# First layer norm with norm and modulation joined, and extra pairs' rows turned a pair ahead under nested branches

**Profile.** One profiled execution on the slowest core, in us unless ns is written; L12 is line 12 of the kernel. 1 busy time (PEld: TensorE's weight loads), 2 busy tenths in 40 slices (PEclk: granted clock), 3 DMA queues, 4 the chain that ended last, 5 costly groups with the idle time before them and its releaser, 6 DMA issues.

```text
span 741.5 us, 10794 instructions
## 1 busy us (share of the span) xinstructions
PE 617.3 (83%) x4458; PEld 392.8 (53%) x4458; DVE 327.8 (44%) x592; ACT 135.0 (18%) x356; POOL 103.2 (14%) x144
## 2 busy tenths in 40 slices
PE   3679999899998798999754999888888878878494
PEld 2459999676765564454443655444444444435241
DVE  2463361655524552375675245433333333343248
ACT  1442351334343053011120100000000000000100
POOL 3000000100001202000012233322222222222100
PEclk9979999999998587999955899988999999989797
DMA  8981330003009798501499599999999999996243
GB/s 301 369 220 58 66 114 2 14 1 114 1 3 383 257 384 213 197 29 42 170 364 356 196 408 408 408 405 407 406 408 408 408 400 398 402 399 267 77 187 117
DMA packets 75899, 181.03 MB, mean 244 GB/s; under 512 B 22164, under 2 KB 26108, under 8 KB 75844
## 3 DMA queue, kind: packets, MB, share of 16 engines
q1 hardware_dynamic: 65220, 163.39, 59.5%
q0 software_dynamic: 7936, 14.09, 5.5%
q10 hardware_dynamic: 2688, 2.77, 1.1%
HBM read 176.25 MB, written 14.45 MB: 257 GB/s over the span
## 4 chain that ended last, share of the span: by engine, by line
PE 48%; SPq 25%; DVE 11%; DMA 8%; issue 4%; ACT 3%; DVEq 0%; ACTq 0%; POOLq 0%
SPq L431 24%; PE bank L941 9%; PE bank L1175 7%; PE bank L1279 6%; PE bank L1008 6%; PE bank L1297 3%; DMA ring<-in_moe_w_up_dram 3%; DMA ring<-in_ada_w_dram 2%; PE bank L895 2%; PE bank L990 2%; DMA x_tok<-in_x_sample_dram 2%; PE bank L1138 1%; PE bank L1061 1%; PE bank L1142 1%; PE bank L1032 1%
## 5 line engine op out<-in xcount | busy, mean ns | idle before, releaser
L1279 PE MATMUL bank<-late_w,xT 128*64 128x256 f32 x672 | 88.5, 423 | 19.8 <-DMA late_w<-in_moe_w_up_dram 15.9
L1279 PEld LDWEIGHTS bank<-late_w,xT 128*64 128x64 f32 x672 | 55.1, 152 | 59.3 <-DMA late_w<-in_moe_w_up_dram 26.5
L1279 PE MATMUL bank<-ring,xT 128*64 128x256 f32 x480 | 65.6, 435 | 16.9 <-DMA ring<-in_moe_w_up_dram 15.1
L1759 DVE COPY xT<-bank 128x512 f32<-128x512 f32 x36 | 24.7, 692 | 124.1 <-PE bank L1265 123.7
L1279 PEld LDWEIGHTS bank<-ring,xT 128*64 128x64 f32 x480 | 39.6, 157 | 47.2 <-DMA ring<-in_moe_w_up_dram 23.9
L838 ACT ACTIVATE sgl<-bank 128x128 f32<-128x128 f32 x36 | 10.0, 278 | 250.0 <-PE bank L1279 250.0
L601 POOL DMA_INDIRECT expert_rows<-ye,dsti x36 | 36.6, 1016 | 125.1 <-DVE ye L1778 125.1
L594 POOL DMA_INDIRECT xg<-h_scratch,srci x38 | 38.9, 1025 | 105.7 <-PE bank L1265 94.1
L1775 DVE SCALAR_TENSOR_TENSOR S<-bank,modrt,S 128x512 f32<-128x512 f32 x36 | 27.0, 751 | 37.3 <-PE bank L1297 37.3
L1297 PE MATMUL bank<-late_w,hT 128*64 128x512 f32 x168 | 40.7, 604 | 1.2 <-issue 1.2
L1008 PE MATMUL bank<-ring_r,h_high 128*128 128x512 f32 (+1 forms) x140 | 38.4, 415 | 0.0
(11 more groups left out here) (309 smaller groups left out, 883.3 us busy)
## 6 DMA issues: line engine op xcount, KB each, us to landing
ring<-in_ada_w_dram SPq DMA_DIRECT2D x22, 1024.0 KB, 10.3
late_w<-in_moe_w_gate_dram SPq DMA_DIRECT2D x21, 1024.0 KB, 16.5
late_w<-in_moe_w_up_dram SPq DMA_DIRECT2D x21, 1024.0 KB, 20.1
late_w<-in_moe_w_down_dram SPq DMA_DIRECT2D x21, 1024.0 KB, 19.9
ring<-in_moe_w_down_dram SPq DMA_DIRECT2D x15, 1024.0 KB, 20.1
ring<-in_moe_w_gate_dram SPq DMA_DIRECT2D x15, 1024.0 KB, 16.4
ring<-in_moe_w_up_dram SPq DMA_DIRECT2D x15, 1024.0 KB, 20.2
ring<-in_w_in_dram SPq DMA_DIRECT2D x7, 1024.0 KB, 6.0
```

The source lines that it names most:

```text
L1279: mm = pe.matmul(bank[2 + a][f * C:(f + 1) * C, 0:2 * P], x, w[:, kk, f, :, :], start=(kk == 0), stop=(kk == KD - 1))
```

**Starting point.**

| what | value |
|---|---|
| time, median of 3 runs (lowest to highest) | 745.6 us (738.8 to 747.38) |
| the profiled execution: its own time; its span | 743.77 us; 741.5 us |
| busy: PE (matmul), PEld (weight load), DVE, ACT, POOL | 617.3, 392.8, 327.8, 135.0, 103.2 us |
| chain that ended last, by engine | PE 48%, SPq 25%, DVE 11%, DMA 8%, issue 4%, ACT 3% |
| 426 to 500 us (experts): PE busy, DMA share, GB/s | 68.06 of 74.00 us, 1.03, 407 |
| 380 to 408 us (router): PE busy, DVE busy, DMA share, GB/s | 10.78, 16.91 of 28.00 us, 0.99, 369 |
| 408 to 426 us (first experts): DMA share, GB/s | 0.56, 194 |
| 695 to 703 us: PE busy, DVE busy, DMA share | 0.19, 1.15 of 8.00 us, 0.35 |

**Task.**

```python
x = layer_norm(DEEPNORM_ALPHA * x + gt1 * mix, ln1_g, ln1_b)
h2 = x * (1 + sc2) + sh2
x = layer_norm(DEEPNORM_ALPHA * x + gt2 * hier_moe(h2, ...), ln2_g, ln2_b)

def layer_norm(x, g, b):
    mu = jnp.mean(x, -1, keepdims=True)
    var = jnp.mean(jnp.square(x - mu), -1, keepdims=True)
    return (x - mu) * lax.rsqrt(var + LN_EPS) * g + b
```

**Change tried.** The prefetch of the fifth expert (`e - 2` = 2) waits for another semaphore. On DVE three rows are formed once for the prompt and once for the sample, `mod[1] + (1 + mod[2]) * ln1_b` and `(1 + mod[2]) * ln1_g`, so that the modulated rows come straight from the normalised ones in two passes. The passes that give the layer norm's own output, `x_scale` and `x_shift`, come behind them, and those of the last two tiles later still; the scaling on ScalarE (ACT) follows them. The branches of the extra pairs are nested on all five engines. TensorE turns the rows of the first extra pair ahead of the branches, and those of each next pair inside the pair before; DVE copies them out there too.

```diff
...
@@ -445,7 +445,7 @@
                         sp.wait_ge(*freed([m for m in range(N0) if PLACE[m] == p][-1]))
                 elif e < R:
                     if r == 0:
-                        sp.wait_ge(*((pe_y, NT), (h2_ready, NP), (h2_ready, NT))[e - 2])
+                        sp.wait_ge(*((pe_y, NT), (h2_ready, NP), (x_norm, NT))[e - 2])
                 elif r < 2:
                     sp.wait_ge(pe_gu[k], n)
                 else:
@@ -454,8 +454,9 @@
 
             sp.wait_ge(ov_ready, 1)
             pairs = sp.value_load(ovi[0:1, 0:1], min_val=0, max_val=NOV // 2)
-            for i in range(NOV // 2):
-                with sp.If(pairs > i):
+            with ExitStack() as taken:
+                for i in range(NOV // 2):
+                    taken.enter_context(sp.If(pairs > i))
                     for b in (E + 2 * i, E + 2 * i + 1):
                         k = b % R
                         e = sp.value_load(ovi[0:1, b - E + 1:b - E + 2], min_val=0, max_val=E - 1)
@@ -613,8 +614,9 @@
                     gather(e + 2, e % 2)
                 if e >= 2:
                     scatter(e - 2, e % 2)
-            for i in range(NOV // 2):
-                with pool.If(pairs > i):
+            with ExitStack() as taken:
+                for i in range(NOV // 2):
+                    taken.enter_context(pool.If(pairs > i))
                     for b in (E + 2 * i, E + 2 * i + 1):
                         if b + 2 < NBLK:
                             pool.wait_ge(pe_xe, b + 1)
@@ -815,6 +817,7 @@
             def scale_x(j):
                 r = ROWS[j]
                 x = x_tok[0:r, j, :]
+                act.wait_ge(x_norm, j + 1)
                 act.activation(x, x, ACT.Copy, scale=ALPHA).then_inc(x_al, 1)
 
             evac_gt2(0)
@@ -823,7 +826,7 @@
                     evac_h2(j - 1)
                 if j < NT:
                     rstd(j)
-                if j >= 1:
+                if 1 <= j < NP:
                     scale_x(j - 1)
                 if j == NT:
                     evac_gt2(1)
@@ -831,6 +834,8 @@
             act.wait_ge(r_ex0, 1)
             link(act.activation(rt[:, 0, 0:NT * NG], rt[:, 0, 0:NT * NG], ACT.Exp))
             act.activation(rs[:, 5, :], rs[:, 5, :], ACT.Exp).then_inc(r_ex, 1)
+            scale_x(NP - 1)
+            scale_x(NP)
 
 
             def silu(a, w, used):
@@ -851,8 +856,9 @@
                     evac_hT((e - 1) % 2, e)
             act.wait_ge(ov_ready, 1)
             pairs = act.value_load(ovi[0:1, 0:1], min_val=0, max_val=NOV // 2)
-            for i in range(NOV // 2):
-                with act.If(pairs > i):
+            with ExitStack() as taken:
+                for i in range(NOV // 2):
+                    taken.enter_context(act.If(pairs > i))
                     for b in (E + 2 * i, E + 2 * i + 1):
                         silu(b % 2, None, (pe_gu[b % R], b // R + 1))
                     for b in (E + 2 * i, E + 2 * i + 1):
@@ -1313,15 +1319,20 @@
                     down(b % 2, b % R, 16 * (b // R + 1), b + 1, b - 1 if b >= 2 else None)
             pe.wait_ge(ov_ready, 1)
             pairs = pe.value_load(ovi[0:1, 0:1], min_val=0, max_val=NOV // 2)
-            for i in range(NOV // 2):
-                with pe.If(pairs > i):
-                    for b in (E + 2 * i, E + 2 * i + 1):
-                        turn_x(b % 2, 16 * (b // 2 + 1), b - 1)
+            for b in (E, E + 1):
+                turn_x(b % 2, 16 * (b // 2 + 1), b - 1)
+            pe.wait_ge(xe_ev, E + 2)
+            with ExitStack() as taken:
+                for i in range(NOV // 2):
+                    taken.enter_context(pe.If(pairs > i))
                     for b in (E + 2 * i, E + 2 * i + 1):
                         gate_up(b % 2, b % R, 32 * (b // R + 1), b + 1, b - 1)
                     for b in (E + 2 * i, E + 2 * i + 1):
                         turn_h(b % 2, b + 1, b)
+                        if b + 2 < NBLK:
+                            turn_x(b % 2, 16 * ((b + 2) // 2 + 1), b + 1)
                         down(b % 2, b % R, 16 * (b // R + 1), b + 1, b - 1)
+                    pe.wait_ge(xe_ev, min(E + 2 * i + 4, NBLK))
 
 
             def sum_out(j):
@@ -1590,13 +1601,6 @@
                 link(dve.bn_stats(st[:, 6:12], x[:, 512:D]))
                 dve.bn_aggr(st[:, 12:14], st[:, 0:12]).then_inc(done, 1)
 
-            def ln_finish(x, j, rows):
-                r = ROWS[j]
-                st = stat[0:r, j % 2, :]
-                link(dve.reciprocal(st[:, 13:14], st[:, 13:14]))
-                link(dve.tensor_scalar(x, x, st[:, 12:13], st[:, 13:14], ALU.subtract, ALU.mult))
-                link(dve.tensor_tensor(x, x, rows[0:r, 0, :], ALU.mult))
-
             def logits(j):
                 r = ROWS[j]
                 dve.wait_ge(pe_rt, j + 1)
@@ -1606,8 +1610,6 @@
                 r = ROWS[j]
                 md = modP if j < NP else modS
                 x = x_tok[0:r, j, :]
-                if j == NP:
-                    dve.wait_ge(s_mods, 48)
                 dve.wait_ge(pe_y, j + 1)
                 if j < NP:
                     for half in range(2):
@@ -1622,26 +1624,49 @@
                 link(dve.scalar_tensor_tensor(x, x, ALPHA, ytmp[0:r, :], ALU.mult, ALU.add))
                 ln_stats(x, j, v_ready)
 
+            def joined(md, r):
+                link(dve.scalar_tensor_tensor(ytmp[0:r, :], md[2][0:r, :], 1.0, ln1[0:r, 1, :], ALU.add, ALU.mult))
+                link(dve.tensor_tensor(md[1][0:r, :], md[1][0:r, :], ytmp[0:r, :], ALU.add))
+                link(dve.scalar_tensor_tensor(md[2][0:r, :], md[2][0:r, :], 1.0, ln1[0:r, 0, :], ALU.add, ALU.mult))
+
             def modulated(j):
                 r = ROWS[j]
                 md = modP if j < NP else modS
                 x = x_tok[0:r, j, :]
-                dve.wait_ge(v_ln, j + 1)
+                st = stat[0:r, j % 2, :]
                 if j == 0:
                     dve.wait_ge(s_ln1, 32)
                     dve.wait_ge(s_modb, 32)
-                ln_finish(x, j, ln1)
-                link(dve.tensor_tensor(x, x, ln1[0:r, 1, :], ALU.add))
+                    joined(modP, P)
+                if j == 1:
+                    dve.wait_ge(s_mods, 48)
+                    joined(modS, LS)
+                dve.wait_ge(v_ln, j + 1)
+                link(dve.reciprocal(st[:, 13:14], st[:, 13:14]))
+                link(dve.tensor_scalar(x, x, st[:, 12:13], st[:, 13:14], ALU.subtract, ALU.mult))
                 if j >= 2:
                     dve.wait_ge(h2_st[j % 2], 16 * (j // 2))
                     dve.wait_ge(pe_ht, 2 * (j - 1))
-                link(dve.scalar_tensor_tensor(h2[0:r, j % 2, :], md[2][0:r, :], 1.0, x, ALU.add, ALU.mult))
+                link(dve.tensor_tensor(h2[0:r, j % 2, :], x, md[2][0:r, :], ALU.mult))
                 dve.tensor_tensor(h2[0:r, j % 2, :], h2[0:r, j % 2, :], md[1][0:r, :], ALU.add).then_inc(h2_ready, 1)
+                if j < NP - 1:
+                    x_scale(j)
+                    x_shift(j)
+
+            def x_scale(j):
+                x = x_tok[0:ROWS[j], j, :]
+                link(dve.tensor_tensor(x, x, ln1[0:ROWS[j], 0, :], ALU.mult))
+
+            def x_shift(j):
+                x = x_tok[0:ROWS[j], j, :]
+                dve.tensor_tensor(x, x, ln1[0:ROWS[j], 1, :], ALU.add).then_inc(x_norm, 1)
 
             for j in range(NT + 1):
                 if j < NT:
                     residual(j)
                     modulated(j)
+                else:
+                    x_scale(NP - 1)
                 if j >= 1:
                     logits(j - 1)
 
@@ -1731,11 +1756,14 @@
             dve.tensor_tensor(weight_hot, block01, bcast(wts[:, :, :].rearrange("p k j -> p (k j)").unsqueeze(2), [P, I2, NBLK]),
                               ALU.mult).then_inc(hotw_ready, 1)
 
+            x_shift(NP - 1)
             dve.wait_ge(pe_tbl, 1)
             link(dve.tensor_scalar(ent[:, :], bank[7][:, 0:NBLK], 2.0, halfc[:, 0:1], ALU.mult, ALU.add))
             link(dve.tensor_scalar(second_row, ent[:, :], 2.0 * KSTEP, -2.0 * KSTEP, ALU.is_ge, ALU.mult))
             dve.tensor_tensor(srci[:, :], ent[:, :], second_row, ALU.add).then_inc(tbl_ready, 1)
             link(dve.tensor_copy(dsti[:, :], ent[:, :]))
+            x_scale(NP)
+            x_shift(NP)
             dve.wait_ge(pe_wtb, 1)
             for kind in range(2):
                 dve.tensor_copy(wsl[:, kind, :], bank[5 + kind][:, 0:NBLK]).then_inc(wsl_ready, 1)
@@ -1793,12 +1821,16 @@
                     gated_rows(e - 1, 16 * ((e - 1) // 2) if e >= 3 else None)
             dve.wait_ge(ov_ready, 1)
             pairs = dve.value_load(ovi[0:1, 0:1], min_val=0, max_val=NOV // 2)
-            for i in range(NOV // 2):
-                with dve.If(pairs > i):
-                    for b in (E + 2 * i, E + 2 * i + 1):
-                        evac_x(b % 2, b + 1, gate_up_done(b - 2))
+            for b in (E, E + 1):
```

(9 more changed lines are left out.)

**Estimate beforehand.** The prediction took the weight stream to bound the experts, with TensorE limiting the front's gain. Front 3.2 us, extra pairs even and end 3.5 us sum to 6.7 us, from 745.6 to 738.3 us, range 732 to 745.

**Effect.** Change in run time: -1.1%.

| | before | after |
|---|---|---|
| median (lowest to highest), 4 runs each | 746.49 us (738.8 to 747.49) | 735.69 us (732.51 to 739.15) |
| ratio, with its 95% interval | | 0.9887 [0.9846, 0.9929] |
| profiled execution: its own time; its span | 743.77; 741.5 us | 739.15; 736.8 us |
| idle TensorE before the sums over the residual | 8.80 us | 2.27 us |

The kernel is faster by 1.13%, which of 746.5 us is 8.4 us, with an interval of 5.3 to 11.5 us. The two medians lie further apart, 10.8 us; the ratio on record with its interval is what the text goes by. The whole change was run once more for the experiments, on another occasion with 11 runs of before: 0.9901 [0.9864, 0.9938], 7.4 us.

What follows compares the result with a forecast made beforehand.

Steps and rivals of the forecast that it cites:

- front: First layer norm up to the experts' start: last route 3.6 us earlier, less 0.4 us for the fifth expert's load, 3.2 us.
- the extra pairs: Extra pairs' branches: 1.7 us before the second pair's gate matmuls saved, offset by waits, turns and copies; last scatter even.
- the end: Sums after the extra pairs: one jump replaces six, sums over rows read back start earlier, at most 4.8 us, taken as 3.5.
- The class with the larger chance: Whole kernel's time within 1% of before, chance 0.51, against 0.42 for faster by over 1%.
- TensorE was held to be the limit: Last layer norm tile: DVE's passes give 4.9 us, but TensorE's mod matmuls move only 2.5 us, so the route wins 3.6.
- The late load of the fifth expert: Weight queue: load comes about 18 us later, while the queue is still busy with earlier weights; 0.4 us charged.
- The way to slower: Late fifth expert empties the queue, useless turns and copies hold up the last pair: 755 us; slower by over 1%, 0.07.
- a saved idle time of 1.7 us: Before the second extra pair's gate matmuls: 1.7 us go, against 0.7 before the first branch and turns of 0.4 a pair.
- The bound of 4.8 us: Sums over the rows read back, at the end: the most that their earlier start could win, 4.8 us.
- a colder clock: TensorE's sums at the end: a lower clock cuts the gain from at most 4.8 us to 3.5.

**Why the prediction was right, and where its steps were not.**

The forecast was 738.3 us from 745.6, 1% faster, and 735.69 from 746.49 was measured, ratio 0.9887 [0.9846, 0.9929]. The total held, but partly by luck. The layer norm part ("front") was put at 3.2 us and brought 6.8; the extra pairs were put at nothing and in the traces cost 3.8 of them again; the end was put at 3.5 us and brought 1.6 to 2.2 in the traces of the whole change. The class with the larger chance, within 1%, was not the measured one, 1.13%, though the interval spans the border. The three terms add up to 6.7 us, which from 745.6 gives 738.9; 738.3 lies between that and the 737.1 that the profiled 743.8 would give.

**The main cause is the layer norm part.** Alone it gave 736.02 us, ratio 0.9911 [0.9884, 0.9938], against 0.9887 and 0.9901 for the whole change in two measurements. On the last two tiles of the first layer norm the vector engine is what the other engines wait for, and two of its passes of 1.2 us a tile moved out of that chain into waits of the router. All times that follow are counted from the transposes of the third tile, which stood 0.7 us later in the trace of the whole change. The last tile's rows are ready 5.0 us earlier, the first gather goes out 5.8 us earlier (394.74 for 399.82), the first gate matmuls start 6.8 us earlier (402.57 for 408.62), and the next expert load is issued 6.3 us earlier (408.96 for 414.55). The weight stream carries the gain on: with the layer norm part alone the last scatter comes 6.8 us earlier too.

**The step that failed in the front: TensorE was held to be the limit, at 3.6 us.** The prediction let the last tile's route start only when TensorE's mod matmuls were done, and moved these by 2.5 us. They moved by 4.7 us (their end came at 374.06 instead of 378.07), and the last route starts 5.0 us earlier, the whole of what the vector engine's four passes give. TensorE's durations had been taken over from the trace before, and there it had stood idle for 3.58 us and worked at a granted clock of 0.57, near its lower level of 1.2 GHz. With 1.05 us idle the clock stayed at 1.00, which is 2.4 GHz, and the fourth tile's router matmuls took 1.97 us, not 3.63; the mod matmuls behind them were granted 0.56 and took the same 1.9 us a group as before. The Trainium skill, "TensorE: Matmul & The Clock Gate", section "Part 1: The HAM clock gate (the 'warmup' mystery)", says that an idle array falls back to half its clock; by that page, these two traces agree: the transposes and the router matmuls took 1.48 and 3.63 us after the long idle time, 1.09 and 1.97 after the short one.

The faster clock is not itself the gain. In the trace with nothing but the branches nested TensorE also kept its clock, and its mod matmuls ended 2.3 us earlier, but the last tile's transposes started 21.9 us after the third tile's, just as before, because they wait for the vector engine. With the layer norm part alone the clock fell during the fourth tile's router matmuls, which took 2.53 us after an idle time of 1.06, and the last tile's transposes still came 5.0 us earlier.

**The other 1.8 us of the front had no term.** In the trace of the whole change 0.8 us come on the way to the first gather: the last tile's transposes and router matmuls take 0.68 and 0.71 us, not 1.06 and 1.17. Another 1.0 us comes between the issue of the gather and the first matmul on its rows, which takes 5.8 us, not 6.8. In all five traces with the layer norm part this takes 4.3 to 5.8 us, in the three without it 6.6 to 6.9. Why the gather is faster was not tried; the fifth expert's load, which in these kernels is issued behind the gather and not ahead of it, is one possible reason: with the layer norm part alone, where it takes 4.4 us, the DMA engines had a share of 0.92 and 321 GB/s from 395 to 400 us, against 1.01 and 388 in the whole change.

**The late load of the fifth expert, for which 0.4 us was charged, cost nothing that the trace shows.** It was issued 15 us later (396.49 for 381.57), not 18, but the DMA engines had a share of 1.01 to 1.02 up to 405 us, and the next load came at 409. It was not tried alone. The way to slower that the prediction named, an empty queue that turns the gain into a loss, falls with the layer norm part's own time, which holds that late load.

**The extra pairs were to come out even; in the whole change they lose.** The prediction weighed a saved idle time of 1.7 us against turns and copies, and had no term for the last up matrix. With the layer norm as before they did come out even: nested branches with turned rows put the last scatter 0.15 us later, and that kernel took 742.45 us, ratio 0.9985 [0.9951, 1.0018]. In the whole change the turned rows let TensorE reach the last up matrix 4 us before it is there. It waits 4.16 us, its clock falls (0.55 over the next 6.5 us), and the gate matmuls take 6.52 us, where the kernel with the layer norm part and the nested branches but without turned rows takes 3.67. Then the vector engine copies rows of a third pair that nobody uses: the last scatter follows the last down matmuls by 3.97 us, not 2.97. These two, 2.9 and 1.0 us, are the 3.8 to 3.9 us by which the last scatter is later than without turned rows; the up matrix itself comes at the same time in both. The cause of the wait was shown by loading 4 MB less of weights: it went, and the matmuls took 3.62 us. So the useless copies and the held-up last pair, which the prediction named among its ways to slower, did happen, but gave back less than was won. In the times this loss does not show: 0.9901 for the whole change and 0.9898 without turned rows, each with an interval of 0.35% to either side. Whether the turned rows cost 3.0 to 3.4 us at the end, as single traces say, or nothing, stays open; no run shows that they win anything.

**The end was put at 3.5 us: TensorE idled for 8.8 us in six branches not taken, and nested there is one jump.** The mechanism was right: the idle time falls from 8.80 us to 1.72 with the nested branches alone, and the sums over the rows read back start 5.0 to 5.9 us after their issue, not 10.3. (The bound of 4.8 us should have been 5.1, from 710.1 to 705.) What reaches the end is less: 1.3 to 2.2 us from the last scatter on in four traces of kernels with nested branches (alone, with the layer norm part, and twice the whole change). In these TensorE idles again, for 4.0 to 4.4 us, before the rows read back, and starts at a lower clock: in the whole change the first stretch of these sums had 0.72, and the first tile was ready after 5.2 us, not 3.7. In the one trace where this second idle time was 2.2 us (nested branches and turned rows, the layer norm as before) the clock was 1.00 and 3.3 us were won. So the prediction's remark on a colder clock was the right one, and its size was too small. The nested branches alone took 739.98 us, ratio 0.9957 [0.994, 0.9975], that is 3.2 us; beside the layer norm part the times do not show it clearly (0.9898 with both, 0.9911 with the layer norm part alone).

The five jumps saved on TensorE come to an estimated (8.80 - 1.72) / 5 = 1.4 us each. The Trainium skill, "Runtime: NRT & Kernel Launch", section "Instruction fetch mechanics", says that a taken branch whose target is not in the pages at hand waits until the page is fetched. That fits a cost of this size, but no run here shows it: from 694 to 702.5 us the instruction queues move 3 packets in the kernel before and 3 with the branches nested.

**The sum.** From the traces the whole change won 5.4 us and 4.9 us from the mark on; the times say 8.4 us (5.3 to 11.5) and 7.4 us (4.6 to 10.1). The profiled execution of before, 743.77 us, lay below the median of its group, and that of after, 739.15 us, was the slowest of its four. The remaining 2.5 to 3 us are not assigned to a place, and lie within the intervals.

**What to carry to other kernels.**

When a chain of the vector engine is what TensorE waits for, a pass moved out of it brings its full length as long as no other engine takes over as the limit. To tell whether TensorE will, take its durations from rows at the clock it will have, not from rows behind a long idle time: here the slow rows cut a gain of 5.0 us to 3.6. Work moved ahead in front of a stream of loads that sets its own time wins nothing, and a longer wait followed by a lower clock can make it a loss; ask first when the last load lands. The same holds for an idle time that is removed just ahead of another wait. Several conditions of which each implies the one before, with large bodies, are cheaper nested than in a row: one jump leaves them all.

**What the runs showed of the hardware.**

A jump over the untaken body of an extra pair cost TensorE an estimated 1.4 us, from 8.80 us of idle time with six in a row and 1.72 us with one.

TensorE's gate matmuls (32 of 256 columns) took 3.67 us at full clock and 6.52 us after a wait of 4.16 us, granted 0.55; after waits of 1.38 and 1.56 us they took 3.67 us, and after one of 2.06 us, in the kernel before, 5.36 us.

Late in the stream a 1 MB load took about 22 us from issue to use (656.66 to 678.7 us), with earlier loads queued before it.
